# All 24 weight pieces of an expert split into two parts, four of the remainders made on GpSimd, row transposes earlier, and a gather that skips unused places

## The chip, the cores and the metric

The kernel runs on one core of one Trainium2 chip. The metric is the device time of one execution in microseconds (us). Before the change it is 1971.41 us, the median of three runs (1971.18 to 1973.3).

## What is computed

One decoder layer over 512 tokens of width 1024 (and 16 learned meta tokens): an attention group and a gated DeltaNet group side by side, an output projection, and then a mixture of 32 experts of which each token takes four. The change lies in the mixture of experts alone:

```
def expert_block(args):
    xe, e = args
    gu = xe @ w_gate_up[e] + b_gate_up[e]
    gate = jnp.minimum(gu[:, 0::2], SWIGLU_LIMIT)
    up = jnp.clip(gu[:, 1::2], -SWIGLU_LIMIT, SWIGLU_LIMIT)
    glu = gate * jax.nn.sigmoid(gate * SWIGLU_ALPHA)
    return (glu * (up + 1.0)) @ w_down[e] + b_down[e]
```

The rows of an expert are gathered in blocks of 128 places, each row is weighted by its gate and added to its token's sum. All arrays are float32; `w_gate_up` is 1024 x 2048 and `w_down` 1024 x 1024 for each expert.

## The kernel before

**The stage.** After the two head groups, the output projection and the router, a loop runs over *items*: an item is one expert with one block of 128 places. There are 33 items in this run (32 experts, one of which needs a second block). 512 tokens times four choices over 33 x 128 places leaves some 48% of the places in use; an unused place points at a dump row behind the 512 real ones.

**Pieces.** The weights of an item are 24 pieces of 128 x 1024 float32 (512 KB each): pieces 0 to 7 are the first half of gate_up, 8 to 15 its second half, 16 to 23 the down projection. SyncE (queue SP) fetches them in order into `ring`, twelve places in SBUF (`load`, `fetch`, L464 to L476). A load of piece n waits until the piece that had the place has been used.

**Split pieces.** Twenty-one of the pieces are split: ScalarE rounds a piece to the fast float32r form (`round_piece`, L895 to L900, `w_hi`), VectorE makes what is left over (`split_piece`, L1479 to L1483, `w_lo`, both inputs in SBUF), and TensorE multiplies hi x hi, hi x lo and lo x hi (`products`, L1952 to L1964), three matmuls of 512 columns for each half of the piece, six in all. `w_hi` and `w_lo` have seven places (`RING`); a place comes free when TensorE has used it (`piece_used`).

**Plain pieces.** Pieces 0, 8 and 16 are not split: TensorE multiplies them as float32 straight out of `ring` (`plain`, L1945 to L1950), and only when it has done so is their place in `ring` free (`plain_used`, L469).

**Between the products.** `clamp` and `times_sigmoid` (VectorE, L1485 to L1500) with `sigmoid` (ScalarE) make the activation of one half; `transpose_act` turns it on TensorE, `copy_actT` (ScalarE) and `low_actT` (VectorE, L1508 to L1510) split it. The rows of the next item come by an indirect DMA that GpSimd (POOL) issues (`gather_rows`, L535 to L537); `transpose_rows` turns them on TensorE, `copy_xe` and `low_xe` (L1502 to L1505) split them. `weigh_y` (ScalarE, L921 to L926) scales the result out of PSUM, and GpSimd adds it to the sums in memory by a second indirect DMA (L574).

**What sets the order.** Each engine has one queue in order, and the order in it is written out by hand: the bodies of the loops at L947 (ScalarE), L1519 (VectorE), L1978 (TensorE) and L559 (GpSimd). Each step waits on semaphores. ScalarE and VectorE do the first five pieces of the next item (`AHEAD`) before `weigh_y`, and the rest after it. GpSimd does little in the loop: small copies (`gather_idx`, `gcol` at L564, `acc_idx` at L568, `sel`) and the two indirect DMAs.

The VectorE body before is, in the order of its queue: splits 5 to 11 (numbers of split pieces), clamp 0, split 12, times_sigmoid 0, splits 13 to 16, low_actT 0, splits 17 and 18, clamp 1, times_sigmoid 1, splits 19 and 20, low_actT 1, splits 0 and 1 of the next item, low_xe, splits 2 to 4.

Of the kernel before, what the change touches and what calls it, by code (L numbers as in the profile page):

```python
# [16 lines left out]
ALU = mybir.AluOpType  # L17
# [7 lines left out]
RING = 7  # L25
SPLITS = 21
AHEAD = 5
# [88 lines left out]
def hybrid_layer(nc, konst, x, meta_tokens, norm_mix_w, w_in, q_norm_w, k_norm_w, kv_norm_w, w_kv_up, conv_w,  # L116
                 a_log, dt_bias, delta_norm_w, w_out, norm_ffn_w, w_router, b_router, w_gate_up, b_gate_up,
                 w_down, b_down, out):
    with ExitStack() as ctx:
# [31 lines left out]

        w_hi = [place(f"w_hi{b}", 3 * 4096 + 2048 * b if b < 6 else AT_R2 + 2048, 1024, F32R) for b in range(RING)]
        w_lo = [place(f"w_lo{b}", 3 * 4096 + 2048 * b + 1024 if b < 6 else AT_R2 + 3072, 1024, F32R) for b in range(RING)]

        xe = place("xe", AT_R1 + 3072, 128)
        xe_hi = place("xe_hi", AT_R1 + 3200, 896, F32R)
        xe_lo = place("xe_lo", AT_R2 + 4096, 896, F32R)
# [4 lines left out]
        actT0 = place("actT0", AT_R3 + 6528, P)  # L162
# [233 lines left out]
        def split_piece_number(s):  # L396

            return 8 * (s // 7) + s % 7 + 1
# [30 lines left out]
        def _(sp):  # L429
# [76 lines left out]
        def _(pool):  # L506
# [16 lines left out]
            pool.dma_start(xs[SEQ:SEQ + P, :], x[0, 0:P, :]).then_inc(spare_in, 16)  # L523
# [35 lines left out]
            with pool.Fori(0, items) as i:  # L559
# [3 lines left out]
                pool.wait_ge(index_ready, 2 * i + 2)  # L563
# [16 lines left out]
        def _(act_e):  # L580
# [326 lines left out]
            def copy_xe(i):  # L907

                act_e.wait_ge(x_ps, i + 1)
                A(xe[:, :], psum[:, 0:128], ACT.Copy).then_inc(xe_whole_ready, 1)  # L910
                A(xe_hi[:, :], psum[:, 128:1024], ACT.Copy).then_inc(xe_hi_ready, 1)

            def copy_actT(i, half):

                act_e.wait_ge(actT_ps, 2 * i + half + 1)
                if half == 0:
                    A(actT0[:, :], ps[6][:, 0:P], ACT.Copy).then_inc(actT0_ready, 1)
                c = slice(512 * half + (P if half == 0 else 0), 512 * half + 512)
# [1110 lines left out]
```

## Time and profile before

| quantity | value |
|---|---|
| median of three runs | 1971.41 us |
| the profiled execution: its own time | 1973.69 us |
| its span, first to last instruction | 1971.3 us |
| TensorE busy | 1831.4 us, 93% |
| TensorE weight loads | 1399.9 us, 71% |
| VectorE busy | 1442.0 us, 73% |
| ScalarE busy | 1100.3 us, 56% |
| GpSimd busy | 239.4 us, 12% |
| DMA traffic | 493.44 MB, of it 449.18 MB on SP's queue |
| the loop over items | from about 715 us to 1956 us |
| chain that ended last | PE 49%, DMA 22%, VectorE 14%, SP's queue 5% |

Busy shares are means over stages with different limits; the change touches only the loop over items, so what matters is read from one turn of that loop. A matmul's end is modelled, so the time from the start of one to the start of the next says more than its duration. The time of the execution is 2.4 us above its span.

### The profile page before, as it was taken

The numbers are of one execution on the slowest core, as the hardware profiler recorded it, in microseconds if no ns is written. First come the engines' busy times: TensorE is split into PE (matmuls) and PEld (weight loads), VectorE is DVE, ScalarE is ACT, GpSimd is POOL, SyncE is SP. The second block draws the span as 40 slices with busy tenths as digits, with TensorE's granted clock in tenths as the row PEclk, the third lists the DMA queues.
The fourth block names the chain that finished last, engine by engine and source line by source line (L and its number), as shares of the span: only waits on it lengthen the run. The fifth ranks groups of instructions, "written<-read, shape, count | busy, mean of one in ns | idle before, by whom it ended". The sixth has DMA issues, their size and how long they took to land.

```text
span 1971.3 us, 27696 instructions
## 1 busy us (share of the span) xinstructions
PE 1831.4 (93%) x8279; PEld 1399.9 (71%) x8279; DVE 1442.0 (73%) x2029; ACT 1100.3 (56%) x1497; POOL 239.4 (12%) x289
## 2 busy tenths in 40 slices
PE   4999856787999899999999999999999999999996
PEld 4986736775674667777777777777777777777774
DVE  4556545668822568888888888888878888888886
ACT  4443231113321247767767767777777776776774
POOL 0000002210000011211211111121121121121120
PEclk8999858986559879999999999999999999999998
DMA  7102210000005169999999999999999999999999
GB/s 254 65 1 71 80 60 1 1 22 1 1 0 187 43 199 354 345 369 375 353 361 372 362 348 375 376 339 376 374 339 375 375 344 370 374 352 364 374 359 321
DMA packets 141422, 493.44 MB, mean 250 GB/s; under 512 B 16946, under 2 KB 18180, under 8 KB 141156
## 3 DMA queue, kind: packets, MB, share of 16 engines
q1 hardware_dynamic: 129328, 449.18, 60.2%
q0 software_dynamic: 11920, 43.67, 8.4%
q8 instruction: 25, 0.41, 0.1%
q14 instruction: 17, 0.14, 0.0%
q10 hardware_dynamic: 132, 0.03, 0.0%
HBM read 469.24 MB, written 26.74 MB: 252 GB/s over the span
## 4 chain that ended last, share of the span: by engine, by line
PE 49%; DMA 22%; DVE 14%; SPq 5%; issue 4%; ACT 4%; POOL 0%; DVEq 0%; ACTq 0%; POOLq 0%
DMA ring<-in_w_down 20%; PE psum L1961 5%; PE psum L1962 5%; PE psum L1963 5%; SPq L476 5%; DVE w_lo L1482 4%; PE psum L1949 3%; PE psum L1871 3%; ACT w_hi L900 2%; PE psum L1840 2%; DMA ring<-in_w_gate_up 1%; PE psum L1935 1%; PE psum L1819 1%; PE psum L1607 1%; PE psum L1609 1%
## 5 line engine op out<-in xcount | busy, mean ns | idle before, releaser
L1482 DVE TENSOR_TENSOR w_lo<-ring,w_hi 128x1024 fp32r<-128x1024 f32 x698 | 822.4, 1218 | 194.0 <-ACT w_hi L900 190.1
L900 ACT ACTIVATE w_hi<-ring 128x1024 fp32r<-128x1024 f32 x698 | 715.5, 1055 | 152.5 <-DMA ring<-in_w_gate_up 72.6
L1961 PE MATMUL psum<-w_hi,xe_hi 128*128 128x512 f32 x924 | 390.4, 423 | 0.0
L1963 PE MATMUL psum<-w_hi,xe_lo 128*128 128x512 f32 x924 | 361.4, 391 | 0.0
L1962 PE MATMUL psum<-w_lo,xe_hi 128*128 128x512 f32 x924 | 360.4, 390 | 0.0
L1961 PEld LDWEIGHTS psum<-w_hi,xe_hi 128*128 128x128 f32 x924 | 173.8, 188 | 49.5 <-issue 15.1
L1962 PEld LDWEIGHTS psum<-w_lo,xe_hi 128*128 128x128 f32 x924 | 173.8, 188 | 49.3 <-issue 15.9
L1961 PE MATMUL psum<-w_hi,actT_hi 128*128 128x512 f32 x462 | 201.8, 437 | 0.2
L1963 PEld LDWEIGHTS psum<-w_hi,xe_lo 128*128 128x128 f32 x924 | 173.4, 188 | 37.6
L1962 PE MATMUL psum<-w_lo,actT_hi 128*128 128x512 f32 x462 | 183.3, 397 | 0.0
L1963 PE MATMUL psum<-w_hi,actT_lo 128*128 128x512 f32 x462 | 181.9, 394 | 0.0
L541 POOL CAST sel<-kc 128x128 fp32r (+1 forms) x68 | 25.8, 380 | 840.9 <-ACT y L926 840.9
L1949 PE MATMUL psum<-ring,xe 128*128 128x512 f32 x264 | 125.4, 598 | 0.0
L1961 PEld LDWEIGHTS psum<-w_hi,actT_hi 128*128 128x128 f32 x462 | 86.8, 188 | 32.5 <-issue 12.7
L1962 PEld LDWEIGHTS psum<-w_lo,actT_hi 128*128 128x128 f32 x462 | 87.0, 188 | 24.1 <-issue 7.9
L1963 PEld LDWEIGHTS psum<-w_hi,actT_lo 128*128 128x128 f32 x462 | 86.8, 188 | 21.0
L905 ACT ACTIVATE r<-r 128x512 f32<-128x512 f32 x66 | 41.7, 631 | 93.9 <-DVE r L1490 93.9
L1949 PEld LDWEIGHTS psum<-ring,xe 128*128 128x128 f32 x264 | 50.2, 190 | 38.2 <-issue 32.3
L926 ACT ACTIVATE y<-psum,r 128x1024 f32<-128x1024 f32 x33 | 36.8, 1115 | 59.6 <-PE psum L1963 59.6
L842 ACT ACTIVATE ring<-psum 128x256 f32<-128x256 f32 (+1 forms) x54 | 19.0, 361 | 87.3 <-PE psum L1781 86.0
L1949 PE MATMUL psum<-ring,actT 128*128 128x512 f32 x132 | 62.0, 592 | 0.0
L536 POOL DMA_INDIRECT xg<-xs,gather_idx x34 | 60.6, 1783 | 5.5 <-issue 0.5
(362 smaller groups left out, 2756.3 us busy)
## 6 DMA issues: line engine op xcount, KB each, us to landing
ring<-in_w_gate_up SPq DMA_DIRECT2D x540, 512.0 KB, 9.8
ring<-in_w_down SPq DMA_DIRECT2D x264, 512.0 KB, 10.2
ring<-in_w_in SPq DMA_DIRECT2D x6, 2048.0 KB, 16.8
ring<-in_w_out SPq DMA_DIRECT2D x2, 2048.0 KB, 15.4
acc<-h POOLq DMA_DIRECT2D x8, 512.0 KB, 5.3
ring<-in_x SPq DMA_DIRECT2D x4, 512.0 KB, 9.0
h<-in_x SPq DMA_DIRECT2D x4, 512.0 KB, 6.9
xs<-r POOLq DMA_DIRECT2D x4, 512.0 KB, 3.4
```

The costliest lines, as they stand in the source:

```text
L476: sp.dma_start(raw_piece(n), expert_piece(e, n)).then_inc(raw_in[n % RAWS], 16)
L536: pool.indirect_dma_start(xg[:, :], None, xs, bass.IndirectOffsetOnAxis(ap=gather_idx[:, 0:1], axis=0))\
L900: A(w_hi[s % RING][:, :], raw_piece(n), ACT.Copy).then_inc(w_hi_ready, 1)
L905: A(sg[:, c], gm[:, c], ACT.Sigmoid, scale=ALPHA).then_inc(sg_ready, 1)
L926: A(y[:, :], psum[:, 2048:3072], ACT.Copy, scale=gcol).then_inc(y_ready, 1)
L1482: V.tensor_tensor(w_lo[s % RING][:, :], raw_piece(split_piece_number(s)), f32(w_hi[s % RING][:, :]), ALU.subtract)\
L1840: M(o, pT[q % 2][:, P * b:P * b + P], vA[:, b, AD * hh:AD * hh + AD], start=(b == 0), stop=False)
L1871: i = M(ps[2 + half][:, :], oT[:, k, :], w_group(4 + half)[:, k, :], start=(k == 0), stop=(k == KD - 1))
L1949: ins = M(ps[n // 8 * 2 + half][:, :], lhs, raw_piece(n)[:, 512 * half:512 * half + 512], start=(n == 16), stop=False)
L1961: M(o, hi[:, kk], wh[:, c], start=False, stop=False)
L1962: M(o, hi[:, kk], wl[:, c], start=False, stop=False)
L1963: ins = M(o, lo[:, kk], wh[:, c], start=False, stop=(k == 7))
```

## The change

- Every one of the 24 pieces is split; the plain multiplication, the unsplit first columns (`xe`, `actT0`) and their semaphores go. The numbers of pieces and of split pieces are now the same.
- `w_hi` and `w_lo` have eight places.
- The remainders of pieces 9, 13, 17 and 21 (`ON_POOL`) are made by GpSimd (`low_piece`), the other twenty by VectorE.
- A place in `ring` is free when the remainder of its piece is made, for every piece.
- TensorE turns the rows of the next item right after piece 15, not after piece 19 of the old count; ScalarE and VectorE split them earlier too, ahead of the second half of the activation.
- The gather reads only the 512 real rows and leaves out places whose index lies beyond them; the gathered tile is set to zero once ahead of the loop.

The core of the diff:

```diff
-RING = 7
-SPLITS = 21
+RING = 8
+SPLITS = 24
+ON_POOL = (9, 13, 17, 21)
...
-                if was % 8 == 0:
-                    sp.wait_ge(plain_used, 3 * before + was // 8 + 1)
+                if was in ON_POOL:
+                    sp.wait_ge(w_lo_pool, len(ON_POOL) * before + lows_on_pool(was) + 1)
                 else:
-                    sp.wait_ge(w_lo_ready, SPLITS * before + splits_through(was))
+                    sp.wait_ge(w_lo_ready, (SPLITS - len(ON_POOL)) * before + lows_on_vector(was) + 1)
...
-                pool.indirect_dma_start(xg[:, :], None, xs, bass.IndirectOffsetOnAxis(ap=gather_idx[:, 0:1], axis=0))\
-                    .then_inc(gather_in, 16)
+                pool.indirect_dma_start(xg[:, :], None, xs[0:SEQ, :], bass.IndirectOffsetOnAxis(ap=gather_idx[:, 0:1], axis=0),
+                                        bounds_check=SEQ - 1, oob_is_err=False).then_inc(gather_in, 16)
...
+            def low_piece(i, s):
+
+                pool.wait_ge(w_hi_ready, SPLITS * i + s + 1)
+                nc.gpsimd.tensor_tensor(w_lo[s % RING][:, :], raw_piece(s), f32(w_hi[s % RING][:, :]), ALU.subtract).then_inc(w_lo_pool, 1)
...
                 gather_rows()
+                low_piece(i, ON_POOL[0])
 
                 pool.wait_ge(acc_done, 16 * i + 64)
                 nc.gpsimd.tensor_copy(acc_idx[:, :], idx_tab[:, bass.ds(i, 1)]).then_inc(index_ready, 1)
+                low_piece(i, ON_POOL[1])
                 pool.wait_ge(bias_used, i + 1)
                 select_bias(0, e_next)
-                pool.wait_ge(index_ready, 2 * i + 3)
+                for s in ON_POOL[2:]:
+                    low_piece(i, s)
+                pool.wait_ge(index_ready, 2 * i + 4)
...
             def split_piece(i, s):
 
+                if s in ON_POOL:
+                    return
...
             with dve.Fori(0, items) as i:
-                for n in range(AHEAD, 12):
+                for n in range(AHEAD, 14):
                     split_piece(i, n)
                 clamp(i, 0)
-                split_piece(i, 12)
+                split_piece(i, 14)
                 times_sigmoid(i, 0)
-                for n in range(13, 17):
+                for n in range(15, 20):
                     split_piece(i, n)
                 low_actT(i, 0)
-                split_piece(i, 17)
-                split_piece(i, 18)
+                split_piece(i, 20)
+                split_piece(i, 21)
                 clamp(i, 1)
+                split_piece(i, 22)
                 times_sigmoid(i, 1)
-                split_piece(i, 19)
-                split_piece(i, 20)
+                low_xe(i + 1)
+                split_piece(i, 23)
+                split_piece(i + 1, 0)
                 low_actT(i, 1)
-                for n in range(2):
-                    split_piece(i + 1, n)
-                low_xe(i + 1)
-                for n in range(2, AHEAD):
+                for n in range(1, AHEAD):
                     split_piece(i + 1, n)
...
-                for s in range(11, 14):
+                for s in range(13, 16):
                     products(i, s, xe_hi, xe_lo)
-                pe.wait_ge(actT0_ready, i + 1)
+                transpose_rows(i + 1)
+                pe.wait_ge(actT_ready, 2 * i + 1)
                 pe.wait_ge(y_ready, i + 1)
-                plain(i, 16, actT0[:, :])
-                pe.wait_ge(actT_ready, 2 * i + 1)
-                for s in range(14, 16):
+                for s in range(16, 19):
                     products(i, s, actT_hi, actT_lo)
                 transpose_act(i, 1)
-                products(i, 16, actT_hi, actT_lo)
-                transpose_rows(i + 1)
+                products(i, 19, actT_hi, actT_lo)
                 pe.wait_ge(actT_ready, 2 * i + 2)
-                for s in range(17, 21):
+                for s in range(20, 24):
                     products(i, s, actT_hi, actT_lo)
```

The queue of VectorE at the end of the loop's body, before. `w_lo` with its place is a split, `r1` the activation, `actT_lo` low_actT 1, `xe_lo` low_xe.

```order
L1500 TENSOR_TENSOR r1_50<-r1_50 128x512 [waits sg_ready]
L1481 REGISTER_ALU
L1482 TENSOR_TENSOR w_lo5_65<-ring_49,w_hi5_58 128x1024 [waits w_hi_ready]
L1482 TENSOR_TENSOR w_lo6_66<-ring_49,w_hi6_59 128x1024 [waits w_hi_ready]
L1510 TENSOR_TENSOR actT_lo_72<-psum,actT_hi_71 128x512 [waits actT_hi_ready]
L1481 ISA
L1482 TENSOR_TENSOR w_lo0_60<-ring_49,w_hi0_53 128x1024 [waits w_hi_ready]
L1481 REGISTER_ALU
L1482 TENSOR_TENSOR w_lo1_61<-ring_49,w_hi1_54 128x1024 [waits w_hi_ready]
L1504 REGISTER_ALU
L1505 TENSOR_TENSOR xe_lo_69<-psum,xe_hi_68 128x896 [waits xe_hi_ready]
```

The same place in the changed kernel:

```order
L1504 TENSOR_TENSOR r1_50<-r1_50 128x512
L1508 REGISTER_ALU
L1509 TENSOR_TENSOR xe_lo_70<-psum,xe_hi_69 128x1024
L1486 TENSOR_TENSOR w_lo7_68<-ring_49,w_hi7_60 128x1024
L1485 ISA
L1486 TENSOR_TENSOR w_lo0_61<-ring_49,w_hi0_53 128x1024
L1514 TENSOR_TENSOR actT_lo_73<-psum,actT_hi_72 128x512
L1485 REGISTER_ALU
```

Ahead of low_actT 1 there now stand low_xe and two splits (piece 23 and piece 0 of the next item), where there were two splits.

The queue of GpSimd in the loop, before, from the gather to the scatter:

```order
L536 DMA xg<-xs,gather_idx 128x1024
L567 ISA
L568 ISA [waits acc_done]
L568 COPY acc_idx<-idx_tab 128x1
L541 ISA [waits bias_used]
L541 COPY sel_74<-kc 128x128
L571 REGISTER_ALU
L572 REGISTER_ALU [waits index_ready]
L541 ISA [waits y_ready]
L541 COPY sel_75<-kc 128x128
L574 DMA acc<-y,acc_idx 640x1024
```

The same stretch of the changed kernel, up to the last remainder:

```order
L533 DMA xg<-xs,gather_idx 128x1024
L542 ISA
L543 TENSOR_TENSOR w_lo_62<-ring,w_hi_54 128x1024 [waits w_hi_ready]
L571 ISA
L572 ISA [waits acc_done]
L572 COPY acc_idx<-idx_tab 128x1
L542 REGISTER_ALU
L543 TENSOR_TENSOR w_lo_66<-ring,w_hi_58 128x1024 [waits w_hi_ready]
L538 ISA [waits bias_used]
L538 COPY sel_75<-kc 128x128
L542 REGISTER_ALU
L543 TENSOR_TENSOR w_lo_62<-ring,w_hi_54 128x1024 [waits w_hi_ready]
```

The remainders of pieces 9, 13, 17 (and 21 behind it) now stand between the gather and the scatter, each 128 x 1024 with both inputs in SBUF.

## Rows read from the trace of the kernel before

**Rows 1.** Busy time of the engines in one turn, then granted clock, DMA share, GB/s.

```profile
1000.00:1037.50 37.50, 37.36 (x160) 28.26 (x160) 31.46 (x33) 26.74 (x32) 5.32 (x7) 1.00 0.99 364
```

**Rows 2.** The instruction behind the scaled result: count, first and last start.

```profile
L926 ACT ACTIVATE y<-psum,r x33: 1114/1114/1117, 753.9 to 1953.9; 128x1024 f32<-128x1024 f32 x33
```

**Rows 3.** TensorE: plain piece (chain of waits), then timeline: split passes, six apart; one wait.

```profile
1129.55 1.73 PE psum L1949 x4
...
1136.59 0.39 PE L1961 MATMUL psum<-w_hi,xe_hi 128*128 128x512 f32 x1
...
1137.95 0.39 PE L1961 MATMUL psum<-w_hi,xe_hi 128*128 128x512 f32 x1
...
1157.97 0.66 PE L1942 MATMUL psum<-kc,r 128*128 128x128 f32 x4 [0.39 <-DVE r L1500]
```

**Rows 4.** Timeline of VectorE from clamp 0 to the next clamp 0.

```profile
1142.18 0.68 DVE L1490 TENSOR_SCALAR r<-psum 128x512 f32<-128x512 f32 x1
...
1148.66 3.78 DVE L1482 TENSOR_TENSOR w_lo<-ring,w_hi 128x1024 fp32r<-128x1024 f32 x3 [1.18 <-ACT w_hi L900]
...
1160.10 0.68 DVE L1510 TENSOR_TENSOR actT_lo<-psum,actT_hi 128x512 fp32r<-128x512 f32 x1
...
1162.97 1.08 DVE L1505 TENSOR_TENSOR xe_lo<-psum,xe_hi 128x896 fp32r<-128x896 f32 x1
...
1170.51 6.92 DVE L1482 TENSOR_TENSOR w_lo<-ring,w_hi 128x1024 fp32r<-128x1024 f32 x6 [3.05 <-ACT w_hi L900]
1177.96 1.23 DVE L1482 TENSOR_TENSOR w_lo<-ring,w_hi 128x1024 fp32r<-128x1024 f32 x1 [0.54 <-ACT w_hi L900]
1179.11 0.68 DVE L1490 TENSOR_SCALAR r<-psum 128x512 f32<-128x512 f32 x1
```

**Rows 5.** Timeline of ScalarE: a round that waits for its piece, the result, the rounds after it.

```profile
1147.56 1.06 ACT L900 ACTIVATE w_hi<-ring 128x1024 fp32r<-128x1024 f32 x1 [1.50 <-DMA ring<-in_w_down]
...
1166.89 1.11 ACT L926 ACTIVATE y<-psum,r 128x1024 f32<-128x1024 f32 x1 [1.82 <-PE psum L1963]
...
1169.43 4.84 ACT L900 ACTIVATE w_hi<-ring 128x1024 fp32r<-128x1024 f32 x5
```

**Rows 6.** DeltaNet stage, timeline: GpSimd's and VectorE's operations with both inputs in SBUF.

```profile
286.03 0.89 POOL L521 TENSOR_TENSOR ring<-ring,kc 16x64 f32<-16x64 f32 x3 [50.66 <-DVE small L1213]
...
342.98 0.69 DVE L1218 TENSOR_TENSOR ring<-ring,kc 128x512 f32<-128x512 f32 x1
343.70 1.64 DVE L1219 TENSOR_TENSOR ring<-kc,ring 128x512 f32<-128x512 f32 x1
347.37 0.69 DVE L1224 TENSOR_TENSOR ring<-kc,psum 128x512 f32<-128x512 f32 x1 [2.02 <-PE psum L1773]
...
343.02 1.78 POOL L521 TENSOR_TENSOR ring<-ring,kc 128x512 f32<-128x512 f32 x1 [29.05 <-DVE small L1213]
...
348.89 2.50 POOL L521 TENSOR_TENSOR ring<-ring,kc 128x512 f32<-128x512 f32 x2
...
L521 POOL TENSOR_TENSOR ring<-ring,kc x5: 1270/1273/1716, 344.8 to 350.1; 128x512 f32<-128x512 f32 x5
```

**Rows 7.** The loop, timeline: a split on VectorE and GpSimd's one-column copies.

```profile
1132.82 1.23 DVE L1482 TENSOR_TENSOR w_lo<-ring,w_hi 128x1024 fp32r<-128x1024 f32 x1 [3.07 <-ACT w_hi L900]
...
1133.13 0.96 POOL L564 COPY r<-r 128x1 f32 x1 [0.17 <-POOL gather_idx L533]
...
1142.20 0.18 POOL L568 COPY acc_idx<-idx_tab 128x1 uint32 x1 [6.13 <-DMA acc<-y,acc_idx]
```

**Rows 8.** Waits of SP's queue in eight turns, then two stretches of a turn (columns as Rows 1).

```profile
SPq L476 <- PE psum L1949: 170.5, 24, 7.9
...
1131.20:1141.00 9.80, 9.80 (x45) 8.06 (x44) 6.91 (x6) 7.48 (x9) 4.55 (x4) 1.00 0.87 226
1141.00:1166.80 25.80, 25.39 (x111) 19.13 (x110) 23.96 (x26) 17.44 (x22) 0.43 (x2) 1.00 1.03 410
```

**Rows 9.** Stretches of 4 us ahead of the loop (columns as Rows 1).

```profile
668.00:672.00 4.00, 2.58 (x21) 2.34 (x20) 3.29 (x13) 0.30 (x2) 0.00 (x0) 0.87 0.24 96
672.00:676.00 4.00, 3.39 (x17) 3.26 (x16) 3.69 (x10) 2.16 (x3) 0.53 (x1) 0.50 0.30 113
```

More of the change, by code:

```diff
@@ L150, in hybrid_layer @@
         r3 = place("r3", AT_R3, N_R3)
[L152 to L157, printed above, removed]
+        w_hi = [place(f"w_hi{b}", 3 * 4096 + 2048 * b if b < 6 else AT_R2 + 2048 * (7 - b), 1024, F32R) for b in range(RING)]
+        w_lo = [place(f"w_lo{b}", 3 * 4096 + 2048 * b + 1024 if b < 6 else AT_R2 + 2048 * (7 - b) + 1024, 1024, F32R) for b in range(RING)]
+        xe_hi = place("xe_hi", AT_R1 + 3072, 1024, F32R)
+        xe_lo = place("xe_lo", AT_R2 + 4096, 1024, F32R)
         xg = place("xg", AT_R2 + 5120, 1024)
@@ L394, in raw_piece, with lows_on_vector, lows_on_pool @@
             return ring[:, 1024 * (n % RAWS):1024 * (n % RAWS) + 1024]
-        def split_piece_number(s):
-            return 8 * (s // 7) + s % 7 + 1
+        def lows_on_vector(s):
+            return s - sum(p < s for p in ON_POOL)
+        def lows_on_pool(s):
+            return sum(p < s for p in ON_POOL)
         eidx = ctx.enter_context(nc.sbuf_tensor("eidx", [P, 8 + 1], U32))
@@ L953, in _ @@
                 sigmoid(i, 0)
-                for n in range(12, 17):
+                for n in range(14, 20):
                     round_piece(i, n)
                 copy_actT(i, 0)
-                for n in range(17, 20):
+                for n in range(20, 23):
                     round_piece(i, n)
                 sigmoid(i, 1)
-                round_piece(i, 20)
+                copy_xe(i + 1)
+                round_piece(i, 23)
+                round_piece(i + 1, 0)
                 copy_actT(i, 1)
-                for n in range(2):
-                    round_piece(i + 1, n)
-                copy_xe(i + 1)
-                for n in range(2, AHEAD):
+                for n in range(1, AHEAD):
                     round_piece(i + 1, n)
@@ L1488, in clamp @@
                 gu = psum[:, 1024 * half:1024 * half + 1024].rearrange("p (f two) -> p f two", two=2)
-                dve.wait_ge(piece_used, SPLITS * i + RING + 7 * half + 7)
+                dve.wait_ge(piece_used, SPLITS * i + RING + 8 * half + 8)
                 V.tensor_scalar(gm[:, c], gu[:, :, 0], LIMIT, None, ALU.min).then_inc(gm_ready, 1)
@@ L1504, in low_xe @@
                 dve.wait_ge(xe_hi_ready, i + 1)
-                V.tensor_tensor(xe_lo[:, :], psum[:, 128:1024], f32(xe_hi[:, :]), ALU.subtract).then_inc(xe_ready, 1)
+                V.tensor_tensor(xe_lo[:, :], psum[:, 0:1024], f32(xe_hi[:, :]), ALU.subtract).then_inc(xe_ready, 1)
             def low_actT(i, half):
-                c = slice(512 * half + (P if half == 0 else 0), 512 * half + 512)
+                c = slice(512 * half, 512 * half + 512)
                 dve.wait_ge(actT_hi_ready, 2 * i + half + 1)
@@ L1943, in transpose_act, with products @@
                 ins.then_inc(actT_ps, 1)
-            def plain(i, n, lhs):
-                pe.wait_ge(raw_in[n % RAWS], 32 * i + (16 if n < RAWS else 32))
-                for half in range(2):
-                    ins = M(ps[n // 8 * 2 + half][:, :], lhs, raw_piece(n)[:, 512 * half:512 * half + 512], start=(n == 16), stop=False)
-                ins.then_inc(plain_used, 1)
-            def products(i, s, hi, lo):
-                n = split_piece_number(s)
-                k = n % 8
-                kk = slice(P * (k - 1), P * k) if n < 16 else slice(P * k, P * k + P)
-                wh, wl = w_hi[s % RING], w_lo[s % RING]
-                pe.wait_ge(w_lo_ready, SPLITS * i + s + 1)
-                for half in range(2):
-                    o, c = ps[n // 8 * 2 + half][:, :], slice(512 * half, 512 * half + 512)
-                    M(o, hi[:, kk], wh[:, c], start=False, stop=False)
+            def products(i, s, hi, lo):
+                k = s % 8
+                kk = slice(P * k, P * k + P)
+                wh, wl = w_hi[s % RING], w_lo[s % RING]
+                if s in ON_POOL:
+                    pe.wait_ge(w_lo_pool, len(ON_POOL) * i + lows_on_pool(s) + 1)
+                else:
+                    pe.wait_ge(w_lo_ready, (SPLITS - len(ON_POOL)) * i + lows_on_vector(s) + 1)
+                for half in range(2):
+                    o, c = ps[s // 8 * 2 + half][:, :], slice(512 * half, 512 * half + 512)
+                    M(o, hi[:, kk], wh[:, c], start=(s == 16), stop=False)
                     M(o, hi[:, kk], wl[:, c], start=False, stop=False)
@@ L1982, in _ @@
                 gate_up_bias(0).then_inc(bias_used, 1)
-                plain(i, 0, xe[:, :])
-                for s in range(7):
+                for s in range(8):
                     products(i, s, xe_hi, xe_lo)
```

39 lines of the change are left out of this document (14 added, 25 removed).

## Prediction

> **What bounds it now.** I read first how busy the engines are in one turn of the loop over items, then where TensorE waits in it, then the timeline of VectorE, then the DMA. A turn takes (1953.9 - 753.9) / 32 = 37.5 us [rows 2]. TensorE is busy 37.36 of 37.50 us at the full granted clock, and the DMA share is 0.99 [rows 1]. The reader is to see that TensorE hardly stops: the one wait in the turn that starts at 1129 is 0.39 us, for the activation's second half [rows 3]. So TensorE's work sets the turn, and the DMA is as full. VectorE at 31.46 us looks idle enough, but its order of work forms a chain that is as long. From clamp 0 (1142.18) to the end of low_actT 1 (1160.10 + 0.68) it takes 18.6 us; from there to the start of the scaled result (1166.89) TensorE does the last four pieces, 6.1 us; result, table load and first round take 3.6 us until VectorE's next split (1170.51); seven splits up to the next clamp (1179.11) take 8.6 us [rows 4, 5]. That is 36.9 us, with 1.18 and 0.54 us in which VectorE waited for a round; ScalarE itself waited 1.50 us for a piece to land just ahead of the first of these [rows 4, 5]. Anything that lengthens this chain by more than about 0.6 us lengthens the turn.
>
> **What the change takes away.** A plain piece takes TensorE 1.73 us, a split one six passes, 1.36 us (1136.59 to 1137.95) [rows 3]. Three pieces a turn become split: 3 x 0.37 = 1.1 us less of TensorE, which leaves 37.4 - 1.1 = 36.3 us of work a turn. SP's queue waited 170.5 us in eight turns for TensorE to use a plain piece, up to 7.9 us at once, and in the stretch behind that the DMA moves 226 GB/s against 410 later in the turn [rows 8]. With places freed by remainders these waits go and loads start earlier. Half of a gather (52% of its places, 0.27 MB) stays unmoved: 0.27 MB / 410 GB/s = 0.7 us of DMA a turn, or 1.2 us at 226 GB/s. Both help only a turn that TensorE or the DMA bounds. The eighth place in the rings lets ScalarE run one piece further ahead; it costs nothing. ScalarE has three more rounds (about 1.0 us each: 4.84 us for five [rows 5]) and is not late on the chain except where it follows the result, which stays at 3.6 us.
>
> **What it adds: GpSimd against VectorE.** Four remainders go to GpSimd. The trace has no such operation in the loop, but the DeltaNet stage has GpSimd doing an operation with both inputs in SBUF [rows 6]: one of 128 x 512 takes 1.27 us (the median of five), two take 2.50 us, so the second starts 2.50 - 1.27 = 1.23 us behind the first, and three of 16 x 64 take 0.89 us, about 0.29 us each. From the two, (1.23 - 0.29) / 448 columns = 2.1 ns for a column, so 1024 columns take 1.23 + 512 x 2.1 ns = 2.3 us. The bounds are 1.2 us (a price that doesn't grow with the columns) and 2.5 us (twice 1.23). I take 2.3 us; VectorE does the same in 6.92 / 6 = 1.15 us [rows 4].
>
> The point is what VectorE does meanwhile. At 342.98 it starts an operation with both inputs in SBUF; GpSimd's comes at 343.02 and takes 1.78 us in place of 1.27. VectorE's next, with both inputs in SBUF too, comes at 343.70 and takes 1.64 us in place of 0.69: it stood still until GpSimd's was over [rows 6]. An operation of VectorE with one input in PSUM, inside the same run of GpSimd's, takes its normal 0.69 us (347.37) [rows 6]. In the loop GpSimd's copy of one column takes 0.18 us when VectorE clamps out of PSUM, and 0.96 us when it comes during a split: it ends at 1134.09, a tenth of a us behind that split's end [rows 7], though the next split was already queued, so GpSimd does get its turn between two splits. A split reads both its inputs from SBUF. So each remainder on GpSimd waits for the split that runs, and then holds back VectorE's next split for up to 2.3 us, to save VectorE 1.15 us.
>
> This is also what the Trainium skill says (SBUF — State Buffer, "Who interferes with whom"): the pair of ports that VectorE and GpSimd share is an exclusive lock, and a VectorE instruction with two SBUF inputs contends with a GpSimd instruction that reads SBUF, while one with at most one SBUF input does not. By that rule all four remainders block; without it the turn would be that of the second rival below. The trace agrees on all three points: 1.64 against 0.69 us, 1.78 against 1.27 us, and the unchanged 0.69 us.
>
> **The sum for a turn**, along VectorE's chain, block by block:
> - Clamp 0 to low_actT 1: nine splits before (12 to 20), nine after (14, 15, 16, 18, 19, 20, 22, 23, and 0 of the next item). Added is low_xe, now ahead of low_actT 1: 1.1 us [rows 4]. The remainders of 17 and 21 fall here, since ScalarE rounds 14 and later only once clamp 0 has let its sigmoid go: 2 x 2.3 = 4.6 us, less 0.6 us as low_actT 0 reads PSUM and may run beside one. The wait of 1.18 us for a late piece goes, as VectorE is late now. 18.6 + 1.1 + 4.6 - 0.6 - 1.2 = 22.5 us.
> - Last four pieces on TensorE: still four (20 to 23), 6.1 us.
> - Result to first split: 3.6 us.
> - Seven splits up to the clamp (5 to 8, 10 to 12): 8.6 - 0.5 (the wait) + 2.3 (remainder 9). Remainder 13 stands on GpSimd behind the landing of the scatter, which comes about when clamp 0 does (the wait ended at 1142.20, the clamp began at 1142.18 [rows 4, 7]); between 0 and 2.3 us, half of it taken, 1.1. 11.5 us.
>
> 22.5 + 6.1 + 3.6 + 11.5 = **43.7 us** a turn, 6.2 more than 37.5. TensorE's 36.3 us and the DMA's 37.1 (0.99 x 37.5) less the gather lie well under it, so neither gain shows. Over 32 turns 6.2 x 32 = 198 us. The zeroing of the gathered tile ahead of the loop happens once, beside other work: a us at most. The profiled execution, 1973.7 us, becomes 2172; the median stands 2.3 us lower, so **2170 us**, 10% slower. A measurement of this kernel tells differences above 0.2% (4 us) from none.
>
> **Rivals.**
> - *The blocks are half hidden* (slower, less). GpSimd's remainders may fall where VectorE waits or reads PSUM: it does so for 6 us of every turn. For it: VectorE idled 3.05 us ahead of its first split after the result [rows 4]. Against it: a remainder runs as soon as its round is done, and at those places no round is done. Half of the 4.0 + 3.4 = 7.4 us of blocks gives 43.7 - 3.7 = 40.0 us, 2.5 x 32 = 80 us more: 2050 us. Chance 0.15.
> - *No blocking, TensorE bounds* (faster). If a split in the float32r form with GpSimd's remainder didn't collide as in the DeltaNet stage, the chain would be 43.7 - 7.4 = 36.3 us. TensorE's 36.3 us then decide, with a wait ahead of piece 20: from turning the activation (1157.97 + 0.66) to the end of low_actT 1 (1160.78) it is 2.2 us at best [rows 3, 4], and one piece of 1.36 us covers it, so 0.8 us stay: 37.1 us at most. A gain of 0.4 to 1.2 us a turn, 13 to 38 us: about 1945 us. It decides wherever the blocks sum to less than some 0.8 us a turn. For it: 1.1 us less of TensorE, earlier loads. Against it: [rows 6, 7]. Chance 0.13.
> - *The blocks, and the clock falls too* (slower still). TensorE would stand still 43.7 - 36.3 = 7.4 us a turn, mostly ahead of pieces 16 and 20. Ahead of the loop the granted clock fell from 1.00 to 0.50 (2.4 to 1.2 GHz) with a stretch in which TensorE was busy 2.58 of 4 us [rows 9]. At 1.2 GHz the four last pieces, which lie on the chain, take 5.4 us more; in half of the turns that is 2.7 x 32 = 87 us, 2257 us. Chance 0.12.
> - *The unused places are moved all the same.* That is worth 0.7 to 1.2 us of DMA a turn and changes nothing at 43.7 us, so it needs no chance of its own.
>
> **How the numbers follow.** Forecast 2170 us with chance 0.58, half hidden 0.15, clock 0.12, faster 0.13, and 0.02 for within 0.2%, where blocks and gain would cancel. The forecast's own range comes from its bounds: remainder 13 at 0 or 2.3 us (1.1 x 32 = 35 us either way), a GpSimd operation at 2.5 us (+0.8 a turn, 26 us), and up to 0.6 us more of overlap for each of the others (-55 us): 2080 to 2230. With the half hidden case below it and the clock case above, the range is 2030 to 2270 us; the faster case, 0.13, is left out. Faster 0.13, same 0.02, slower 0.85.
>
> **What would show it.** In the profile after: turns of about 43.7 us from one scaled result to the next; splits on VectorE with a mean well over the 1.2 us of now [rows 7], some near 3.5 us; remainders on GpSimd of 2.4 us or more; TensorE with waits for the remainder or for low_actT ahead of pieces 16 and 20, and busy under 90% in the loop; DMA share well under 0.99; ScalarE no longer waiting for pieces to land. Splits that keep 1.2 us while GpSimd works would make the prediction wrong, and so would a turn of 37 us with TensorE without a wait.

## The result, and the profile after

The changed kernel takes 2203.65 us, the median of four runs (2200.3 to 2204.38), against 1972.36 us before: a ratio of 1.1167, 95% interval 1.1148 to 1.1186. It is 11.7% slower; 2170 us was predicted.

A turn of the loop, from the view of the instruction behind the scaled result (count, first and last start), now takes (2184.5 - 757.6) / 32 = 44.6 us, where it took 37.5 [rows 2]. 32 turns by 7.1 us are 227 of the 231 us that the span grew.

```profile
L929 ACT ACTIVATE y<-psum,r x33: 1114/1118/1119, 757.6 to 2184.5; 128x1024 f32<-128x1024 f32 x33
```

The groups of the page that answer to the question where it went (line, engine, operation, count, busy us, mean ns, idle before and its releaser):

```profile
L1486 DVE TENSOR_TENSOR w_lo<-ring,w_hi 128x1024 fp32r<-128x1024 f32 x665 | 1056.8, 1637 | 183.9 <-ACT w_hi L906 180.1
...
L543 POOL TENSOR_TENSOR w_lo<-ring,w_hi 128x1024 fp32r<-128x1024 f32 x132 | 388.6, 2944 | 194.1 <-ACT w_hi L906 193.4
...
L1959 PE MATMUL psum<-w_hi,actT_hi 128*128 128x512 f32 x528 | 242.7, 460 | 152.3 <-DVE actT_lo L1514 151.7
L1959 PEld LDWEIGHTS psum<-w_hi,actT_hi 128*128 128x128 f32 x528 | 113.9, 216 | 198.0 <-DVE w_lo L1486 170.2
```

VectorE has 33 splits fewer, and they take 1637 ns in the mean. The view of the line shows that this is no general slowness (minimum, median and maximum in ns):

```profile
L1486 DVE TENSOR_TENSOR w_lo<-ring,w_hi x665: 1207/1218/3439, 700.5 to 2181.7; 128x1024 fp32r<-128x1024 f32 x167
...
L543 POOL TENSOR_TENSOR w_lo<-ring,w_hi x132: 2399/2703/3492, 722.5 to 2165.4; 128x1024 fp32r<-128x1024 f32 x132
```

Most splits still take 1.2 us, and some 3.4. (1637 - 1218) ns x 665 = 279 us, 8.4 us a turn, is time in which a split was issued and stood still. TensorE in turn waits for VectorE, for low_actT and for splits, where it waited for hardly anything.

One turn on the timeline of VectorE, from its first split behind a result to low_actT 1 (start, duration, engine, line, count, idle before):

```profile
1162.68 12.46 DVE L1486 TENSOR_TENSOR w_lo<-ring,w_hi 128x1024 fp32r<-128x1024 f32 x7 [4.86 <-ACT w_hi L906]
1175.06 0.68 DVE L1494 TENSOR_SCALAR r<-psum 128x512 f32<-128x512 f32 x1
...
1179.13 8.99 DVE L1486 TENSOR_TENSOR w_lo<-ring,w_hi 128x1024 fp32r<-128x1024 f32 x4
1188.04 0.68 DVE L1514 TENSOR_TENSOR actT_lo<-psum,actT_hi 128x512 fp32r<-128x512 f32 x1
...
1196.83 0.68 DVE L1514 TENSOR_TENSOR actT_lo<-psum,actT_hi 128x512 fp32r<-128x512 f32 x1
...
1207.24 12.47 DVE L1486 TENSOR_TENSOR w_lo<-ring,w_hi 128x1024 fp32r<-128x1024 f32 x7 [4.94 <-ACT w_hi L906]
```

and GpSimd's remainders in the same turn:

```profile
1167.15 2.43 POOL L543 TENSOR_TENSOR w_lo<-ring,w_hi 128x1024 fp32r<-128x1024 f32 x1
1169.53 1.18 POOL L572 COPY acc_idx<-idx_tab 128x1 uint32 x1
1170.68 3.38 POOL L543 TENSOR_TENSOR w_lo<-ring,w_hi 128x1024 fp32r<-128x1024 f32 x1
...
1180.27 3.48 POOL L543 TENSOR_TENSOR w_lo<-ring,w_hi 128x1024 fp32r<-128x1024 f32 x1 [4.98 <-ACT w_hi L906]
1184.55 2.49 POOL L543 TENSOR_TENSOR w_lo<-ring,w_hi 128x1024 fp32r<-128x1024 f32 x1 [0.80 <-ACT w_hi L906]
```

Seven splits take 12.46 us where 7 x 1.14 = 8.0 would do: remainders 9 and 13 lie inside them. Four splits take 8.99 where 4.6 would: remainders 17 and 21. Each costs 2.2 us. Looked at singly, VectorE's splits beside the first and the third remainder are these:

```profile
1167.42 3.25 DVE L1486 TENSOR_TENSOR w_lo<-ring,w_hi 128x1024 fp32r<-128x1024 f32 x1
...
1180.27 1.22 DVE L1486 TENSOR_TENSOR w_lo<-ring,w_hi 128x1024 fp32r<-128x1024 f32 x1
1181.40 3.43 DVE L1486 TENSOR_TENSOR w_lo<-ring,w_hi 128x1024 fp32r<-128x1024 f32 x1
```

At 1167.15 GpSimd comes first, takes its own 2.43 us, and the split issued at 1167.42 ends at 1170.67, one split behind the remainder's end. At 1180.27 split and remainder start together: the remainder takes 3.48 us in place of 2.4, since it waits for that split, and then the next split, at 1181.40, takes 3.43. So they run strictly one after the other, in turns, as the DeltaNet stage had shown [rows 6].

TensorE and the DMA in one turn and in two stretches of it (busy us of PE, PEld, DVE, ACT, POOL; granted clock; DMA share; GB/s):

```profile
1000.00:1044.56 44.56, 37.72 (x164) 30.22 (x164) 38.87 (x32) 28.73 (x33) 20.18 (x11) 0.96 0.90 298
1187.00:1195.00 8.00, 6.15 (x17) 4.91 (x18) 7.97 (x10) 3.43 (x4) 0.04 (x1) 0.57 0.88 306
1198.00:1203.60 5.60, 5.60 (x26) 4.51 (x25) 4.30 (x4) 2.48 (x3) 0.00 (x0) 1.00 0.81 224
```

The DMA has room, and TensorE runs part of a turn at its lower level of 1.2 GHz, as in the third rival, but not in the stretch of the last four pieces (granted clock 1.00), which is on the chain.

### The profile page after: what moved, and what is told of

Read it like the earlier page. It is cut to its first block, busy times and chain, and to the rows that moved or that the text cites. A ratio compares the mean times of both kernels' runs of the same rounds, so it can differ in the third digit from the quotient of the medians.

```text
span 2202.3 us, 28455 instructions
## 1 busy us (share of the span) xinstructions
PE 1860.7 (84%) x8477; PEld 1475.6 (67%) x8477; DVE 1679.2 (76%) x1996; ACT 1158.2 (53%) x1529; POOL 714.8 (32%) x421
## 4 chain that ended last, share of the span: by engine, by line
PE 36%; DVE 31%; issue 20%; ACT 10%; ACTq 1%; DMA 1%; DVEq 1%; POOL 0%; SPq 0%; POOLq 0%
DVE w_lo L1486 18%; ACT w_hi L906 7%; PE psum L1959 4%; PE psum L1961 4%; PE psum L1960 4%; PE psum L1874 3%; ACT L952 2%; DVE actT_lo L1514 2%; DVE r L1494 2%; DVE xe_lo L1509 2%; PE psum L1843 1%; DVE r L1504 1%; PE psum L1822 1%; PE psum L1610 1%; PE psum L1612 1%
## 5 line engine op out<-in xcount | busy, mean ns | idle before, releaser
L1486 DVE TENSOR_TENSOR w_lo<-ring,w_hi 128x1024 fp32r<-128x1024 f32 x665 | 1056.8, 1637 | 183.9 <-ACT w_hi L906 180.1
L906 ACT ACTIVATE w_hi<-ring 128x1024 fp32r<-128x1024 f32 x797 | 775.3, 1045 | 19.1 <-PE psum L1961 19.1
L543 POOL TENSOR_TENSOR w_lo<-ring,w_hi 128x1024 fp32r<-128x1024 f32 x132 | 388.6, 2944 | 194.1 <-ACT w_hi L906 193.4
L1961 PE MATMUL psum<-w_hi,xe_lo 128*128 128x512 f32 x1056 | 412.5, 391 | 0.0
L1960 PE MATMUL psum<-w_lo,xe_hi 128*128 128x512 f32 x1056 | 412.0, 390 | 0.0
L1959 PE MATMUL psum<-w_hi,actT_hi 128*128 128x512 f32 x528 | 242.7, 460 | 152.3 <-DVE actT_lo L1514 151.7
L1960 PE MATMUL psum<-w_lo,actT_hi 128*128 128x512 f32 x528 | 230.4, 436 | 0.0
L1961 PE MATMUL psum<-w_hi,actT_lo 128*128 128x512 f32 x528 | 229.6, 435 | 0.0
L929 ACT ACTIVATE y<-psum,r 128x1024 f32<-128x1024 f32 x33 | 36.9, 1117 | 105.1 <-PE psum L1961 105.1
L1945 PE MATMUL psum<-kc,r 128*128 128x128 f32 x264 | 41.4, 279 | 53.9 <-DVE r L1504 53.9
L519 POOL TENSOR_TENSOR ring<-ring,kc 128x512 f32<-128x512 f32 (+1 forms) x27 | 34.3, 1301 | 157.8 <-DVE small L1215 157.8
```

The costliest lines, as they stand in the source:

```text
L543: nc.gpsimd.tensor_tensor(w_lo[s % RING][:, :], raw_piece(s), f32(w_hi[s % RING][:, :]), ALU.subtract).then_inc(w_lo_pool, 1)
L906: A(w_hi[s % RING][:, :], raw_piece(s), ACT.Copy).then_inc(w_hi_ready, 1)
L1486: V.tensor_tensor(w_lo[s % RING][:, :], raw_piece(s), f32(w_hi[s % RING][:, :]), ALU.subtract)\
L1945: ins = TR(psum[:, 3072 + P * k:3072 + P * k + P], act[:, P * k:P * k + P], ident())
L1959: M(o, hi[:, kk], wh[:, c], start=(s == 16), stop=False)
L1960: M(o, hi[:, kk], wl[:, c], start=False, stop=False)
```

## The experiments

The theory: a GpSimd operation and a split, both reading two operands from SBUF, exclude each other, so each remainder holds VectorE up for its whole length, and VectorE's chain sets the turn. The rivals: GpSimd hands its pieces over too late; the additional splits are too much work; the new order (low_xe ahead of low_actT 1) does it; or GpSimd being busy delays gather and scatter. Medians of "before" in the same sessions lay between 1972.4 and 1975.5 us; turns are read from the start of one scaled result to the next.

| kernel | us | ratio to before (95%) | turn, us |
|---|---|---|---|
| the change | 2203.65 | 1.1167 (1.1148 to 1.1186) | 44.6 |
| none_on_pool | 2084.88 | 1.0575 (1.0558 to 1.0593) | 41.0 |
| write_only | 1957.37 | 0.9931 (0.9913 to 0.9948) | 37.0 |
| idle_reads | 2162.34 | 1.0956 (1.0938 to 1.0974) | 43.3 |
| idle_writes | 1972.9 | 1.0001 (0.9991 to 1.0011) | 37.5 |
| two_on_pool | 2178.86 | 1.1023 (1.1005 to 1.1042) | 43.9 |
| none_filled | 2068.65 | 1.0481 (1.0462 to 1.05) | 40.4 |
| rows_back | 2175.78 | 1.102 (1.0998 to 1.1042) | 43.8 |
| gather_alone | 1958.79 | 0.9906 (0.989 to 0.9923) | 37.0 |
| ahead7 | 1976.9 | 1.0005 (0.9995 to 1.0015) | 37.6 |
| ahead7_xe_later | 1955.27 | 0.9915 (0.9902 to 0.9929) | 36.9 |
| ahead6_xe_later | 1990.94 | 1.0089 (1.0075 to 1.0103) | 38.1 |

### The remainders back on VectorE

```diff
-ON_POOL = (9, 13, 17, 21)
+ON_POOL = ()
```

with the calls of `low_piece` taken out of GpSimd's loop.

> The change with all 24 remainders on VectorE and none on GpSimd. Lock theory (a remainder on GpSimd holds back VectorE's next split for its whole length): a turn loses some 8.8 us of blocks and gains four splits of 1.15 us, 44.6 - 8.8 + 4.6 = 40.4 us, so about 2204 - 4.2 x 32 = 2070 us (2050 to 2095); all splits take 1.2 us. Rival, plain work: the cost is the three more pieces and the longer order on VectorE, so taking the four remainders back makes the turn 4.6 us longer: about 2350 us.

Measured: 2084.88 us. Four more splits on VectorE make the kernel 119 us faster. All 797 splits take 1.2 us again:

```profile
L1482 DVE TENSOR_TENSOR w_lo<-ring,w_hi x797: 1207/1218/1312, 694.0 to 2062.0; 128x1024 fp32r<-128x1024 f32 x200
```

The rival, that the work on VectorE is the whole cost, is out: by it the turn would have grown. That work isn't free either: with all 24 splits on VectorE the kernel is still 5.8% slower than before. The 15 us above the expectation come back below (none_filled).

### GpSimd busy, but not reading

```diff
+                nc.gpsimd.tensor_tensor(tiny, kc[:, 0:1], kc[:, 1:2], ALU.subtract).then_inc(idle_done, 1)
+                nc.gpsimd.memset(idle_out[:, 0:511], 0.0).then_inc(idle_done, 1)
+                nc.gpsimd.memset(idle_out[:, 511:1023], 0.0).then_inc(idle_done, 1)
+                nc.gpsimd.memset(f32(w_lo[s % RING][:, :]), 0.0).then_inc(w_lo_pool, 1)
-                nc.gpsimd.tensor_tensor(w_lo[s % RING][:, :], raw_piece(s), f32(w_hi[s % RING][:, :]), ALU.subtract).then_inc(w_lo_pool, 1)
```

> The change with GpSimd's four remainders replaced by a one-column subtraction and three fills with zeros (two into a spare place, one into w_lo), so GpSimd is about as long busy but reads only one column; the remainders of pieces 9, 13, 17 and 21 are left out of the result. Lock theory: VectorE's splits go back to 1.2 us, the chain falls to some 36 us and TensorE bounds the turn at about 37 us: 1945 to 1975 us. Rival, late supply: GpSimd hands over its four pieces late, whatever it does with its ports, and TensorE waits for them: little below 2204 us as long as the fills take about as long.

Measured: 1957.37 us, a turn of 37.0. VectorE's splits are back at 1.2 us, all of them:

```profile
L1491 DVE TENSOR_TENSOR w_lo<-ring,w_hi x665: 1210/1219/1227, 694.7 to 1935.1; 128x1024 fp32r<-128x1024 f32 x167
```

The timeline of GpSimd shows one such replacement, 2.0 us long in all (1168.09 to 1170.12); the three others of this turn take 2.4, 3.0 and 2.4 us, where a remainder took 2.4 to 3.5:

```profile
1168.09 0.21 POOL L545 TENSOR_TENSOR r<-kc 128x1 f32<-128x1 f32 x1
1168.24 0.52 POOL L546 MEMSET r<- 128x511 f32 x1
1168.70 0.52 POOL L547 MEMSET r<- 128x512 f32 x1
1169.16 0.96 POOL L548 MEMSET w_lo<- 128x1024 f32 x1
```

GpSimd hands over four pieces a turn, not much sooner, TensorE has all its 24 pieces, and 246 us are gone. So neither late supply nor TensorE's or ScalarE's additional work makes the change slow, and nor does the new order by itself: all of it is in this kernel.

### The kernel before, with work on GpSimd that nobody waits for

In the kernel before, four times a turn at the places of the remainders and behind a wait for a round of ScalarE like theirs, once a subtraction of constants, once fills:

```diff
+                nc.gpsimd.tensor_tensor(idle_out, kc[:, 0:1023], kc[:, 1024:2047], ALU.subtract).then_inc(idle_done, 1)
```

> The kernel before, with four subtractions of 128 x 1023 on GpSimd in each turn that read constants from SBUF, write a spare place and that nobody waits for, at the places where the change has its remainders. Lock theory: each holds VectorE up by about 2.2 us, the chain of 37 us grows by up to 8.8 us less about 2 us of waits that it absorbs: a turn of 43 to 46 us, 2150 to 2250 us. Rivals (late supply, more splits, the moved row transposes): nothing of these is in it, so 1972 us, within 10.

Measured: 2162.34 us, 9.6% slower, a turn of 43.3 us. In this kernel the change's splits, order and rings are all absent; only the reading on GpSimd is there, and splits of up to 3.4 us with it:

```profile
L1495 DVE TENSOR_TENSOR w_lo<-ring,w_hi x698: 1209/1218/3444, 695.5 to 2141.8; 128x1024 fp32r<-128x1024 f32 x175
```

It costs 5.8 us a turn, in two parts. From VectorE's first split behind the result to low_actT 1 a turn now takes 31.9 us in the mean of the loop, where it took 27.8: 4.1 us. The last four pieces take 7.8 us in the mean in place of 6.1: 1.7 us. This second part goes with TensorE's clock. TensorE stands still for the activation's second half, and right behind that its granted clock is at half:

```profile
1181.09 0.66 PE L1955 MATMUL psum<-kc,r 128*128 128x128 f32 x4 [3.59 <-DVE r L1513]
...
1182.00:1186.00 4.00, 4.00 (x16) 3.37 (x16) 4.00 (x5) 2.80 (x5) 0.00 (x0) 0.57 1.02 400
```

The rows alone say so; no run fills this wait. That the first part isn't the whole 8.8 us has two reasons that the timeline shows: one of the four falls beside the clamp that reads PSUM, which keeps its 0.68 us, and only the clamp's last step, with both inputs in SBUF, stands still (1.73 in place of 0.69 us):

```profile
1162.20 0.68 DVE L1503 TENSOR_SCALAR r<-psum 128x512 f32<-128x512 f32 x1
1162.80 0.68 DVE L1504 TENSOR_SCALAR r<-psum 128x512 f32<-128x512 f32 x1
1163.51 1.73 DVE L1506 SCALAR_TENSOR_TENSOR r<-r 128x512 f32<-128x512 f32 x1
...
1162.29 2.40 POOL L547 TENSOR_TENSOR r<-kc 128x1023 f32<-128x1023 f32 x1
```

and the waits for landing pieces that this kernel has [rows 4, 5] take up a part.

```diff
+                nc.gpsimd.tensor_tensor(tiny, kc[:, 0:1], kc[:, 1:2], ALU.subtract).then_inc(idle_done, 1)
+                for lo, hi in ((0, 341), (341, 682), (682, 1023)):
+                    nc.gpsimd.memset(idle_out[:, lo:hi], 0.0).then_inc(idle_done, 1)
```

> The kernel before, with a one-column subtraction and three fills of a third of 1023 columns each on GpSimd, four times a turn at the same places, that nobody waits for. Lock theory: fills read nothing from SBUF, only the one column does, so at most a few tenths of a us a turn: 1972 to 1990 us. Rival (GpSimd being busy slows the turn in another way, through its queue, the scatter or the gather being issued later): a good part of what the reading subtractions cost.

Measured: 1972.9 us, a ratio of 1.0001, and no split is held up:

```profile
L1497 DVE TENSOR_TENSOR w_lo<-ring,w_hi x698: 1212/1219/1291, 695.3 to 1951.5; 128x1024 fp32r<-128x1024 f32 x175
```

These fills are shorter than the subtractions (1.1 to 2.1 us with their one column, against 2.4 to 3.4), but the longer ones of write_only, 2.0 to 3.0 us, held up no split either. Fills at the same places cost nothing, so what costs is that GpSimd reads. It is what the Trainium skill says (SBUF — State Buffer, "Who interferes with whom"): a VectorE instruction with two SBUF inputs contends with a GpSimd instruction that reads SBUF, not with one that only writes it. The runs agree: 1.0956 against 1.0001.

### Two of the four, and TensorE's clock

```diff
-ON_POOL = (9, 13, 17, 21)
+ON_POOL = (9, 17)
```

> The change with two remainders on GpSimd (9 and 17) and two back on VectorE (13 and 21). Lock theory, in proportion: half way between four on GpSimd (2204) and none (2085), 2145 us, within 20. Rival: the cost comes from one of the four alone, 13, which stands behind the scatter's landing, or 21, which stands just ahead of low_actT 0; then about 2085 us.

Measured: 2178.86 us, neither of the two. The trace has the reason in another place. From the end of low_actT 1 to the start of the result TensorE does pieces 20 to 23. That takes 6.1 us in all eight turns read of the changed kernel, and as much before; with two on GpSimd it takes 7.7 us in seven of eight turns, and with none in three of eight. In the kernel with none a long and a short stretch look like this (columns as above):

```profile
1156.94:1164.60 7.66, 7.52 (x26) 6.07 (x27) 4.64 (x5) 1.25 (x3) 0.00 (x0) 0.78 0.81 253
1198.91:1205.10 6.19, 6.06 (x26) 4.93 (x27) 4.54 (x4) 1.32 (x3) 0.00 (x0) 1.00 0.88 271
```

The granted clock is 0.78 of full in the long one and 1.00 in the short: part of it runs at 1.2 GHz. Ahead of it TensorE had stood still 2.02 us for low_actT 1. The turns with the short stretch take 42.6 us with two on GpSimd and 40.4 with none, against 44.6 with four: in these the cost is in proportion, some 2.1 us for each two remainders moved. That is 1.05 us for each one: the block of 2.2 less the 1.15 that VectorE then needs for the split. A test of the clock's part, in the kernel with none (with two on GpSimd there was no such run):

```diff
                 products(i, 19, actT_hi, actT_lo)
+                for n in range(8):
+                    M(ps[2][:, :], sel[1][:, :], bias2[:, 0:512], start=True, stop=True)
```

> none_on_pool with eight more matmuls of 512 columns, whose results nobody uses, in TensorE's wait ahead of piece 20 (2.02 us long, the eight take 1.9). In none_on_pool the last four pieces and the result came 7.7 us behind low_actT 1, with TensorE's granted clock at 0.71 there, where the change had 6.1 us at 1.00. If the low clock is what lengthens this stretch, filling the wait keeps the clock and gives back up to 1.6 us a turn: 2035 to 2075 us. Rival: the stretch is longer for another reason, and the eight only take the wait's place: 2085 us or more.

Measured: 2068.65 us, 16 us faster for eight matmuls more in each turn. The stretch takes 6.1 us in all eight turns read, and every turn 40.4. The expectation took 1.6 us for every turn; it was only three of eight: 1.6 x 3/8 x 32 = 19 us. Over the whole loop it was 11 turns of 32, which makes 17 us.

### The parts of the change by themselves

Row transposes, copy_xe and low_xe back behind the second half of the activation, the rest as changed:

```diff
                 times_sigmoid(i, 1)
-                low_xe(i + 1)
                 split_piece(i, 23)
                 split_piece(i + 1, 0)
                 low_actT(i, 1)
+                low_xe(i + 1)
```

> The change with the row transposes back behind piece 19, copy_xe behind copy_actT 1 and low_xe behind low_actT 1. By the chain as predicted, low_xe's 1.1 us leaves the stretch ahead of low_actT 1: 43.5 us a turn, 2204 - 35 = 2169 us (2155 to 2185). Rival: low_xe lay beside TensorE's half-clock stretch and costs nothing there, so 2204 us, within 10.

Measured: 2175.78 us, 28 us faster: inside the range, but by luck, for the 0.8 us a turn come from another place. Clamp 0 to low_actT 1 takes 22.4 us in the mean of the loop, where it took 22.5: low_xe is gone from it, but VectorE waits there for ScalarE's copy of the activation instead. The last four pieces take 6.6 us in place of 6.1. What fell is the stretch from the first split to clamp 0. It took 12.4 us in every turn read of the changed kernel; here it takes 10.2 in 18 of 32 turns. These are the waits in seven turns (us in total, times, longest), then the seven splits ahead of clamp 0 and GpSimd's copy behind the scatter's landing with remainder 13, in a turn of each kind:

```profile
DVE actT_lo L1514 <- ACT actT_hi L922: 5.4, 7, 1.3
...
1154.93 10.26 DVE L1486 TENSOR_TENSOR w_lo<-ring,w_hi 128x1024 fp32r<-128x1024 f32 x7 [2.47 <-ACT w_hi L906]
...
1163.13 0.97 POOL L572 COPY acc_idx<-idx_tab 128x1 uint32 x1 [1.30 <-DMA acc<-y,acc_idx]
1164.07 3.39 POOL L543 TENSOR_TENSOR w_lo<-ring,w_hi 128x1024 fp32r<-128x1024 f32 x1
...
1198.55 12.46 DVE L1486 TENSOR_TENSOR w_lo<-ring,w_hi 128x1024 fp32r<-128x1024 f32 x7 [2.47 <-ACT w_hi L906]
...
1206.34 0.24 POOL L572 COPY acc_idx<-idx_tab 128x1 uint32 x1 [0.89 <-DMA acc<-y,acc_idx]
1206.55 3.37 POOL L543 TENSOR_TENSOR w_lo<-ring,w_hi 128x1024 fp32r<-128x1024 f32 x1
```

Where the scatter lands a little later, remainder 13 falls beside clamp 0, which reads PSUM, and holds up no split ahead of it, only the clamp's last step (1.58 us at 1166.43 in place of 0.69). The turns of the other kind take 44.5 us in the mean, 0.1 less than in the changed kernel. So as to low_xe's place the rival holds: the move by itself gave next to nothing here.

The gather of real rows alone, in the kernel before (with the gathered tile set to zero once ahead of the loop, as in the change):

```diff
-                pool.indirect_dma_start(xg[:, :], None, xs, bass.IndirectOffsetOnAxis(ap=gather_idx[:, 0:1], axis=0))\
+                pool.indirect_dma_start(xg[:, :], None, xs[0:SEQ, :], bass.IndirectOffsetOnAxis(ap=gather_idx[:, 0:1], axis=0),
+                                        bounds_check=SEQ - 1, oob_is_err=False).then_inc(gather_in, 16)
```

> The kernel before with the gather of real rows alone. If TensorE and the chain set the turn, the DMA time saved (0.7 to 1.2 us a turn) shows as the waits for landing pieces that lie on the chain, 0 to 0.5 us a turn: 1957 to 1974 us. Rival: the DMA sets the turn, so the whole saving shows, 1935 to 1950 us.

Measured: 1958.79 us, 0.9% faster, at the fast end of the first range. TensorE is then busy 37.02 of 37.04 us of a turn:

```profile
1000.00:1037.04 37.04, 37.02 (x159) 28.08 (x158) 31.25 (x33) 26.62 (x32) 5.38 (x7) 1.00 0.97 356
```

So TensorE bounds this one. The gather gave 0.5 us a turn. About half of it is time in which TensorE had stood still: 2.0 us in 300 (from 1016 on) before, 0.2 now. Where the other half lay isn't shown.

### A chain without GpSimd, and shorter

All remainders on VectorE, the row transposes back as in rows_back, and seven rounds and splits ahead of the result:

```diff
-AHEAD = 5
+AHEAD = 7
```

> All 24 remainders on VectorE, row transposes back behind piece 19, and seven rounds and splits of the next item ahead of the scaled result where the change has five. By the chain: against none_on_pool two splits fewer between result and clamp 0, 2.3 us, and low_xe off the stretch ahead of low_actT 1, 1.1 us, so 3.4 x 32 = 109 us below 2085: 1976 us (1960 to 2000). Rival: VectorE's sum of work sets the turn, not the order; then 2085 us stays, within 20.

Measured: 1976.9 us, 108 us below none_on_pool; 109 was expected. Both terms of the expectation came out: first split to clamp 0 fell from 10.3 to 8.0 us, clamp 0 to low_actT 1 from 20.4 to 19.2. That the sum fits so closely is luck in part, since two things that it left out cancel: the last four pieces take 6.8 us in place of 6.1, and the low clock, which cost none_on_pool 0.5 us a turn in the mean, is gone (granted clock 1.00 there in every turn read).

```diff
                 low_actT(i, 1)
+                split_piece(i + 1, 1)
                 low_xe(i + 1)
-                for n in range(1, AHEAD):
+                for n in range(2, AHEAD):
                     split_piece(i + 1, n)
```

and the same on ScalarE:

> ahead7 with round and split of piece 1 of the next item ahead of copy_xe and low_xe. In ahead7 VectorE stood still 1.22 us a turn for xe_hi; the split fills it. If VectorE's chain sets ahead7's turn of 37.6 us, it falls to 36.4, where TensorE's 36.3 bounds it: 36.5 us, about 1940 us (1935 to 1955), faster than before and than gather_alone. Rival: ScalarE, which goes from round to round ahead of the result, sets the turn; then 1976 us stays.

Measured: 1955.27 us, a ratio of 0.9915 (0.9902 to 0.9929): 18 us faster than before, where 33 were expected. The turn is 36.9 us. It beats both kernels, and stands level with gather_alone. The split filled the 1.22 us, but only the last four pieces grew shorter, from 6.8 back to 6.1 us, so 0.7 us of that wait had lain on the chain.

> The same with six rounds ahead of the result in place of seven. By the chain one split more stands between result and clamp 0 (1.15 us) while the result comes up to 1 us earlier, since ScalarE has one round less ahead of it: within 0.3 us a turn of ahead7_xe_later, 1940 to 1960 us. Rival: the number of splits behind the result alone counts, 37 us more over the loop.

Measured: 1990.94 us, 36 us slower, so the rival holds here: each split that stands behind the result costs its 1.15 us a turn, and the result a round earlier gave nothing back.

## Why the prediction was right, and where it was off

- **The lock between GpSimd and VectorE**: right, and now shown from four sides. Taking the reading away and leaving the rest gives 1957 us, adding the reading to the kernel before gives 2162, adding fills gives no change, and moving the remainders to VectorE takes 119 us off.
- **The chain and its blocks.** Clamp 0 to low_actT 1: predicted 22.5 us, measured 1175.06 to 1197.51, 22.45. Two small errors in it cancel: remainder 21 didn't run beside low_actT 0, so the two blocks cost 8.99 - 4.56 = 4.4 us and not 4.0, and the rest of the stretch was 0.5 us shorter than summed. Last four pieces 6.1 and result to first split 3.6: both as predicted (1197.51 to 1203.63, to 1207.24). One row was read loosely: GpSimd's copy of one column ended 0.04 us behind the split (1134.09 against 1132.82 + 1.23), not a tenth [rows 7]; nothing hangs on it.
- **The term that was mis-sized** is remainder 13: predicted at half a block, 1.1 us. The last part, predicted 11.5, measures 1207.24 to 1219.63, 12.4 us. The prediction put remainder 13 behind the scatter's landing at about the time of clamp 0. But the scatter lands earlier, GpSimd waits for nothing there, and the remainder falls wholly among the splits; the 18 turns of rows_back show the other case. The scatter's issues in turns from 1000 to 1300, with their median us to landing, before, in the change, in write_only and in rows_back:

```profile
acc<-y,acc_idx POOLq DMA_INDIRECT x8, 10.9
...
acc<-y,acc_idx POOLq DMA_INDIRECT x7, 6.9
...
acc<-y,acc_idx POOLq DMA_INDIRECT x8, 6.2
...
acc<-y,acc_idx POOLq DMA_INDIRECT x7, 9.4
```

A less busy DMA isn't the reason: write_only has a DMA share of 0.99, as before, and lands earliest. All kernels with the early row transposes land in 6.2 to 7.0 us, all others in 9.3 to 10.9; how the one brings the other stays open. The prediction's upper bound for this term, 2.3 us, covers it. 0.9 x 32 = 29 us is most of the 34 us between 2170 and 2204.
- **TensorE and DMA gains hidden**: right for the changed kernel. The gather's gain shows in the kernel before (37.0 us a turn). That of TensorE was real as work and shows in no time: TensorE is busy 36.0 us a turn in write_only, for the 36.3 predicted, but then waits 1.0 us for low_actT 1, so the turn of 37.0 is no shorter than with the gather alone. ahead7_xe_later, with 36.9, is level with it too.
- **The clock rival**: the clock did fall, in every turn read, but not on the chain in the changed kernel (granted clock 0.92 or 0.96 over a turn, 1.00 in the last four pieces). Its price on the chain was over-stated: where it does reach the last four pieces it costs 1.5 us with none or two on GpSimd and up to 2.6 in idle_reads, and the prediction took 5.4.
- **The faster rival** would have given about 1945 us, with 37.1 us a turn as its slow end; write_only, which is that case as nearly as it was built, gives 1957 and 37.0, at that slow end, since the wait ahead of piece 20 is 1.0 us, where 0.8 was predicted.

## What to carry to other kernels

An idle GpSimd is no free help for VectorE when both work out of SBUF with two operands: an operation there costs VectorE its own length, here 2.2 us to save 1.15. Look on the trace for one place where both engines' two-operand operations meet, and compare durations with those alone; then add up the chain of the engine that is held back, not its busy share (31 of 37.5 us looked like room and was none). Before moving work to another engine, look at what stands behind a late result in a queue: two splits moved ahead of it (2.3 us a turn) were worth more than the 1.1 us of TensorE that the change took out.

## What the hardware showed that was not expected

- GpSimd's fills, four times a turn, cost VectorE's splits nothing at all: 1.1 to 2.1 us of them in the kernel before (ratio 1.0001, 0.9991 to 1.0011), and with 2.0 to 3.0 us in write_only the longest split takes 1227 ns.
- Eight additional matmuls a turn make the kernel faster by 16 us, since the granted clock stays at 1.00 where it fell to 0.78 in three turns of eight behind a wait of 2.02 us. In the change longer waits, 3.9 us, lowered the clock too, but the low stretch was over before the last four pieces began.
- Leaving half of a gather unmoved is worth 0.5 us a turn to a kernel whose TensorE is busy 99% of the time.
- A GpSimd operation's price can hang on a few tenths of a us of when it starts: in rows_back remainder 13 costs 2.2 us among VectorE's splits, or 0.9 us beside clamp 0.
